# A hybrid decoder layer on one core: the last quarter of the output projection taken token tile by token tile

### Which function is being tuned?

```python
mixed = jnp.concatenate([y_lru, y_att], axis=-1)
x = x + rms_norm(jnp.einsum("bte,ed->btd", mixed, w_out[l]), norm_mix_post[l])
hm = rms_norm(x, norm_mlp_pre[l])
act = jnp.square(jax.nn.relu(jnp.einsum("btd,df->btf", hm, w_up[l])))
x = x + rms_norm(jnp.einsum("btf,fd->btd", act, w_down[l]), norm_mlp_post[l])
```

### Which lines change?

The first three quarters stay. In the last quarter (tokens 512 to 1023, columns 512 to 1023) all four weight pieces are held at once, pieces 0 and 1 in a free part of `xl`, pieces 2 and 3 in the weight buffers, and TensorE takes tiles 4 and 5, then all transposes of the first half, then tile 6, then tile 7, each over the whole contraction. The tiles of the second half are normalised in three groups (4 and 5, 6, 7), VectorE adds all four residuals, and the residual input is loaded when the second quarter is done. The second half's transposes go in two sets of two tiles, one behind each of the first two up banks, and their splits take 256 columns at a time. The core of the diff:

```diff
-        x_b = yacc[0]
-        hm_b = yacc[1]
+        x_b = sb("x_b", [P, KC, T], F32, at_x)
...
+        def tile_b(n):
+            return x_b[:, 2 * n:2 * n + 2, 0:HALF]
+        def late_out(j):
+            if j < 2:
+                return xl[:, 4 * j:4 * j + 2, 0:HALF], xl[:, 4 * j + 2:4 * j + 4, 0:HALF]
+            return halves(wh[j - 2][:, :]), halves(wl[j - 2][:, :])
+        late = [(0, 1), (2,), (3,)]
...
+            pool.wait_ge(out_bank, 2 * TT)
+            for n in range(TT // 2):
+                t = TT // 2 + n
+                pool.dma_start(tile_b(n), halves(x[0, P * t:P * t + P, :])).then_inc(x_back_late, 16)
+            for t in range(2):
+                pool.wait_ge(y_scaled, t + 1)
+                pool.wait_ge(x_back, 16 * 4)
+                hv = halves(h_sb[:, t, :])
+                nc.gpsimd.tensor_tensor(hv, hv, tile_a(x_a, t), ALU.add).then_inc(h_added, 1)
+            pool.wait_ge(tr_done, 32)
             for half in range(2):
-                if half == 1:
-                    pool.wait_ge(out_bank, 3 * TT)
-                    pool.dma_start(x_b[:, :, :], x[0, T // 2:T, :].rearrange("(t p) d -> p t d", p=P)
-                                   ).then_inc(x_back, 16)
-                for t in range(2):
-                    pool.wait_ge(y_scaled, 4 * half + t + 1)
-                    pool.wait_ge(x_back, 16 * (4 + half))
-                    hv = halves(h_sb[:, 4 * half + t, :])
-                    xv = halves(x_b[:, t, :]) if half else tile_a(x_a, t)
-                    nc.gpsimd.tensor_tensor(hv, hv, xv, ALU.add).then_inc(h_added, 1)
-            pool.wait_ge(h_done, 4)
-            pool.wait_ge(h_added, 4)
-            nc.gpsimd.memset(yacc[0][:, :, :], 0.0).then_inc(acc_zero, 1)
-            pool.wait_ge(tr_done, 32)
-            nc.gpsimd.memset(yacc[1][:, :, :], 0.0).then_inc(acc_zero, 1)
...
+            def first_half_transposes():
+                pe.wait_ge(hm_scaled, 4)
+                for k in range(KC):
+                    if k == 0:
+                        pe.wait_ge(y_copied, 12)
+                    elif k >= 4:
+                        pe.wait_ge(tr_lo, 16 + k - 3)
+                    transposes([hm_a[:, 2 * t + k // 4, HALF + P * (k % 4):HALF + P * (k % 4) + P] for t in range(4)],
+                               k % 4)
+            def late_transposes(n0):
+                for b in range(4):
+                    if n0 == 0 and b == 0:
+                        pe.wait_ge(y_copied, 16)
+                        pe.wait_ge(hm_scaled, 6)
+                    elif n0 == 2:
+                        pe.wait_ge(hm_scaled_v, 2)
+                        pe.wait_ge(tr_lo, 24 + 2 * b + 2)
+                    for k in (2 * b, 2 * b + 1):
+                        for n in (n0, n0 + 1):
+                            at = 2 * P * (k % 2) + P * (n - n0)
+                            mm = pe.transpose(bank(4 + b)[:, at:at + P],
+                                              tile_b(n)[:, k // 4, P * (k % 4):P * (k % 4) + P], ident[:, :])
+                    mm.then_inc(tr_done, 1)
+            def late_tiles(tiles, order):
+                for j in order:
+                    w_h, w_l = late_out(j)
+                    pe.wait_ge(w_lo, P_UP - 4 + j + 1)
+                    for n in tiles:
+                        tok = slice(P * (4 + n), P * (4 + n) + P)
+                        if j == order[0]:
+                            pe.wait_ge(y_copied, 4 + n + 1)
+                        for kk in range(2):
+                            k = mixed_slot(2 * j + kk)
+                            mm = mm3(pe, bank(4 + n), xh[:, k, tok], xl[:, k, tok], w_h[:, kk, :], w_l[:, kk, :],
+                                     j == order[0] and kk == 0, j == order[-1] and kk == 1)
+                        if j == order[-1]:
+                            mm.then_inc(out_bank, 1)
+                    if tiles == late[-1] and j >= 2:
+                        mm.then_inc(piece_used, 1)
...
+            late_tiles(late[0], (0, 1, 2, 3))
+            first_half_transposes()
+            late_tiles(late[1], (2, 3, 0, 1))
+            late_tiles(late[2], (2, 3, 0, 1))
...
-            pe.wait_ge(hm_scaled, 6)
-            pe.wait_ge(hm_scaled_v, 2)
-            for k in range(KC):
-                hm_transposes(1, k)
+                late_transposes(2 * cc)
             for cc in range(2):
-                feature_bank(cc, bank(2 * cc + 1), yh, yl, 1, 24).then_inc(up_done, 1)
+                feature_bank(cc, bank(2 * cc + 1), yh, yl, 1, 32).then_inc(up_done, 1)
...
+            def late_hi(j):
+                p = P_UP - 4 + j
+                if j < 2:
+                    act.wait_ge(out_bank, 2 * TT)
+                else:
+                    act.wait_ge(*used(p - 4))
+                act.wait_ge(raw_loaded[p % 2], 16 * (p // 2 + 1))
+                act.activation(late_out(j)[0], halves(raw[p % 2][:, :]), ACT.Copy).then_inc(w_hi, 1)
+            def late_highs(n0):
+                for k in range(KC):
+                    act.wait_ge(tr_done, 24 + 2 * n0 + k // 2 + 1)
+                    act.activation(yh[:, k, HALF + P * n0:HALF + P * n0 + 2 * P],
+                                   bank(4 + k // 2)[:, 2 * P * (k % 2):2 * P * (k % 2) + 2 * P], ACT.Copy,
+                                   scale=cols[:, C_GMLP + k:C_GMLP + k + 1]).then_inc(tr_hi, 1)
...
-            hi_early(p + 4)
+            late_hi(0)
+            late_hi(1)
             h_squares(0, (2, 3))
             roots(0, pre_var, pre_root)
             hm_tiles(0)
-            hi_early(p + 5)
+            late_hi(2)
             copies(2)
-            p = P_OUT + 12
-            hi_early(p + 2)
+            late_hi(3)
+            copies(3, (0, 1))
             for k in range(4):
                 split_hi(16 + k, yh, C_GMLP, k)
-            hi_early(p + 3)
+            late_root(0, post_var, post_root)
             for k in range(4, KC):
                 split_hi(16 + k, yh, C_GMLP, k % 4)
-            hi_early(p + 4)
-            copies(3)
-            roots(1, post_var, post_root)
-            hi_early(p + 5)
-            h_squares(1, range(4))
-            roots(1, pre_var, pre_root)
+            h_squares(1, (0, 1))
+            copies(3, (2,))
+            late_root(1, post_var, post_root)
+            late_root(0, pre_var, pre_root)
             hm_tiles(1)
-            for k in range(KC):
-                split_hi(24 + k, yh, C_GMLP, 4 + k % 4)
+            hi_early(P_UP)
+            hi_early(P_UP + 1)
+            h_squares(1, (2,))
+            copies(3, (3,))
+            late_root(1, pre_var, pre_root)
+            late_root(2, post_var, post_root)
+            h_squares(1, (3,))
+            late_root(2, pre_var, pre_root)
...
+            def late_sum(n):
+                post_norm(late_slice(n), n + 1)
+                for m in late[n]:
+                    t = 4 + m
+                    y_scale((t,))
+                    dve.wait_ge(x_back_late, 16 * 4)
                     dve.wait_ge(y_scaled, t + 1)
                     hv = halves(h_sb[:, t, :])
-                    xv = halves(x_b[:, n, :]) if half else tile_a(x_a, n)
-                    dve.tensor_tensor(hv, hv, xv, ALU.add).then_inc(h_done, 1)
-            def pre_norm(half):
-                sl = slice(4 * half, 4 * half + 4)
-                dve.wait_ge(h_squared, 4 * half + 4)
-                rsqrt_pre(mean_sq[:, 2, sl], var[:, sl], D, pre_var)
-                dve.wait_ge(pre_root, half + 1)
-                rsqrt_post(var[:, sl], root[:, sl], t1[:, sl], t2[:, sl], rstd[:, 2, sl], pre_rstd)
-                if half == 1:
-                    dve.wait_ge(pre_rstd, 2)
-                    for t in range(2, 4):
-                        dve.tensor_scalar(hm_b[:, t, :], h_sb[:, 4 + t, :], rstd[:, 2, 4 + t:5 + t], None,
-                                          ALU.mult).then_inc(hm_scaled_v, 1)
+                    dve.tensor_tensor(hv, hv, tile_b(m), ALU.add).then_inc(h_done, 1)
+            def late_scale(n):
+                dve.wait_ge(pre_rstd, n + 2)
+                for m in late[n]:
+                    t = 4 + m
+                    dve.tensor_scalar(tile_b(m), halves(h_sb[:, t, :]), rstd[:, 2, t:t + 1], None,
+                                      ALU.mult).then_inc(hm_scaled_v, 1)
+            def late_lo(j):
+                p = P_UP - 4 + j
+                w_h, w_l = late_out(j)
+                dve.wait_ge(w_hi, p + 1)
+                dve.tensor_tensor(w_l, halves(raw[p % 2][:, :]), w_h.bitcast(F32), ALU.subtract).then_inc(w_lo, 1)
+            def late_lows(n0):
+                for k in range(KC):
+                    c = slice(HALF + P * n0, HALF + P * n0 + 2 * P)
+                    dve.wait_ge(tr_hi, 24 + 4 * n0 + k - k % 2 + 2)
+                    dve.scalar_tensor_tensor(yl[:, k, c], bank(4 + k // 2)[:, 2 * P * (k % 2):2 * P * (k % 2) + 2 * P],
```

(180 more changed lines are left out.)

### What did one profiled run look like?

One profiled execution on the slowest core, in us unless ns is written; L12 is line 12 of the kernel. 1 busy time (PEld: TensorE's weight loads), 2 busy tenths in 40 slices (PEclk: granted clock), 3 DMA queues, 4 the chain that ended last, 5 costly groups with the idle time before them and its releaser, 6 DMA issues.

```text
span 1230.7 us, 13528 instructions
## 1 busy us (share of the span) xinstructions
PE 1165.4 (95%) x5232; PEld 939.8 (76%) x5232; DVE 624.8 (51%) x815; ACT 411.5 (33%) x679; POOL 56.3 (5%) x32
## 2 busy tenths in 40 slices
PE   3999999999978999689999999999999999999997
PEld 3888777777655787578888888888888888888885
DVE  5745664755654635554444445445444444444446
ACT  6443922545544336541211221221121122112122
POOL 0000000000020111310000000000000000000014
PEclk9999999999989999889999999999999999999999
DMA  5201232211200322211111210111011121101102
GB/s 197 69 34 34 103 103 79 59 35 38 64 2 1 139 101 85 104 58 45 52 52 35 68 51 28 58 51 51 34 61 41 34 68 51 51 35 52 52 37 118
DMA packets 20980, 74.71 MB, mean 61 GB/s; under 512 B 2720, under 2 KB 2848, under 8 KB 20816
## 3 DMA queue, kind: packets, MB, share of 16 engines
q1 hardware_dynamic: 17504, 63.45, 15.2%
q0 software_dynamic: 1616, 6.49, 1.5%
q10 hardware_dynamic: 1824, 4.29, 1.5%
HBM read 65.82 MB, written 4.19 MB: 57 GB/s over the span
## 4 chain that ended last, share of the span: by engine, by line
PE 56%; DVE 1%; ACT 1%; issue 0%; ACTq 0%
PE pair L295 19%; PE pair L296 19%; PE pair L297 18%; PE pair L424 1%; DVE yacc L1458 0%; ACT yacc L985 0%; ACT junk L979 0%; DVE h_sb L1462 0%; DVE yacc L1449 0%; ACT out_junk L1083 0%; DVE wl L1101 0%; ACT out_junk L1077 0%; DVE var L1108 0%; DVE relu L1389 0%; DVE xl L1393 0%
## 5 line engine op out<-in xcount | busy, mean ns | idle before, releaser
L295 PE MATMUL pair<-yh,wh 128*128 128x512 f32 x512 | 201.3, 393 | 10.8 <-DVE wl L1101 10.8
L1401 DVE TENSOR_TENSOR yacc<-yacc,pair 128x1024 f32<-128x1024 f32 x112 | 136.6, 1220 | 133.1 <-PE pair L297 133.1
L296 PE MATMUL pair<-yl,wh 128*128 128x512 f32 x512 | 200.9, 392 | 0.0
L297 PE MATMUL pair<-yh,wl 128*128 128x512 f32 x512 | 200.5, 392 | 0.0
L296 PE MATMUL pair<-wdl,xh 128*128 128x512 f32 x480 | 187.0, 390 | 0.0
L295 PE MATMUL pair<-wdh,xh 128*128 128x512 f32 x480 | 187.0, 390 | 0.0
L297 PE MATMUL pair<-wdh,xl 128*128 128x512 f32 x480 | 186.8, 389 | 0.0
L1389 DVE TENSOR_TENSOR relu<-relu 128x512 f32<-128x512 f32 x64 | 44.3, 692 | 217.2 <-ACT xh L1035 217.2
L763 ACT ACTIVATE wdh<-raw 128x1024 fp32r<-128x1024 f32 x30 | 30.3, 1054 | 279.7 <-PE pair L297 274.4
L1101 DVE TENSOR_TENSOR wl<-raw,wh 128x1024 fp32r<-128x1024 f32 x74 | 91.2, 1233 | 62.9 <-ACT wh L763 62.9
L295 PEld LDWEIGHTS pair<-yh,wh 128*128 128x128 f32 x512 | 97.1, 190 | 31.9 <-DVE wl L1101 7.1
(11 more groups left out here) (186 smaller groups left out, 1457.1 us busy)
## 6 DMA issues: line engine op xcount, KB each, us to landing
raw<-weights SPq DMA_DIRECT2D x104, 512.0 KB, 3.3
x_sb<-x SPq DMA_DIRECT2D x4, 1024.0 KB, 10.4
q_rot<-q_sb ACTq DMA_DIRECT2D x32, 128.0 KB, 2.3
out<-h_sb SPq DMA_DIRECT2D x7, 512.0 KB, 2.6
x_a<-x POOLq DMA_DIRECT2D x4, 512.0 KB, 5.8
yacc<-x POOLq DMA_DIRECT2D x1, 2048.0 KB, 8.2
cos_t<-rope POOLq DMA_DIRECT2D x1, 1024.0 KB, 5.1
gw_raw<-gate_weights POOLq DMA_DIRECT2D x1, 512.0 KB, 5.3
```

The source lines that it names most:

```text
L295: pe.matmul(o, a_hi, b_hi, start=first, stop=False)
L296: pe.matmul(o, a_hi, b_lo, start=False, stop=False)
L297: return pe.matmul(o, a_lo, b_hi, start=False, stop=last)
L1401: dve.tensor_tensor(y, y, pair[2 + t % 2][:, :], ALU.add).then_inc(y_added, 1)
```

### How long did it take before?

| what | value |
|---|---|
| median of three runs | 1229.89 us (1228.66 to 1230.06) |
| profiled execution, its own time | 1232.48 us |
| its span | 1230.7 us |
| TensorE busy | 1165.4 us, 95% of the span |
| VectorE busy | 624.8 us, 51% |
| ScalarE busy | 411.5 us, 33% |
| TensorE busy, 475 to 500 us | 22.93 of 25 us, granted clock 1.00 |
| TensorE busy, 500 to 510 us | 4.25 of 10 us, granted clock 0.90 |
| TensorE busy, 510 to 520 us | 7.53 of 10 us, granted clock 0.76 |
| TensorE busy, 520 to 530 us | 7.52 of 10 us, granted clock 0.66 |
| TensorE busy, 540 to 550 us | 5.98 of 10 us, granted clock 0.66 |

### What was predicted before the run?

TensorE was taken to set the pace around the change; old waits go, but waits of 5.4 and 10 us before two weights move the up banks' end from 540.0 to near 544: about 4 us slower, 1233.9 us, range 1229 to 1238.

### Did it help?

Run time went up by 0.62%.

The changed kernel took 1237.84 us (median of four runs, 1236.21 to 1240.25) against 1229.35 us for the kernel before (four runs, 1228.66 to 1230.06); the ratio is 1.0062, 95% interval 1.0032 to 1.0092: slower. The size is not known better than that, as runs of one and the same kernel lie several microseconds apart, and the shortest have the highest mean granted clock of TensorE, the longest the lowest: the kernel before ran from 1227.68 us (0.989) to 1237.51 us (0.979) there. At a like clock the two kernels can be told apart: in that second measurement, at 0.984 and 0.985, the five runs of the kernel before took 1231.43 to 1234.14 us and the six of the changed one 1236.06 to 1238.02 us.

What follows compares the result with a forecast made beforehand.

Steps and rivals of the forecast that it cites:

- The wait for piece 2: Last quarter: piece 2, split behind the first half's scaling, ready at 481.0 against TensorE's arrival at 475.7; wait 5.4 us.
- Piece 3: Last quarter's next weight stands behind 4.2 us of copies, ready at 486.3, so tiles 4 and 5 end near 489.
- Tiles 4 and 5 were to end near 489 us: Last quarter: with the weight behind the copies ready at 486.3, these tiles were to end near 489 us.
- The wait before the first up bank: First up weight waits in ScalarE's order for tiles 4 and 5's norm; split to 515.5, TensorE waits 10 us.
- The term that was mis-sized: After the 10 us wait: low-clock restart, four banks, two sets of transposes, about 2 us split waits, ending near 544.
- The sum for the stretch: End of the second half's up banks near 544 against 540.0 us; sum about 4 us slower, 1233.9 us.
- The way to the other side was that the chains on ScalarE and VectorE run 6 us shorter: Before the first up bank: up weight there by 509.5, ending near 1227.9 us; chance of faster 0.14.
- GpSimd adds of tiles 4 to 7: The change was said to take away these adds and the late residual load; no separate size given.

Runs made afterwards that it cites:

- second measurement: The changed kernel run once more with no edit, beside more runs of the kernel before: 1236.54 us, ratio to the kernel before 1.0033 (1.0020 to 1.0046).

### Why was the prediction right?

The prediction was about 4 us slower, 1233.9 us in a range of 1229 to 1238 us, with 0.66 for slower. Measured: 1237.84 us, ratio 1.0062, and 1.0033 on the second measurement, slower in both. The main cause of the slowdown is the order in which ScalarE and VectorE split two weights. The changed kernel takes the last quarter of the output projection token tile by token tile (tiles 4 and 5, then 6, then 7). Weight piece 2 of that quarter was split only behind the scaling of the first half of the tokens, and the first up weight only behind the norm of tiles 4 and 5. TensorE waited 5.3 us for the one and 10.0 us for the other. With the splits of pieces 2 and 3 moved ahead of the scaling alone, the stretch from the third quarter's end to the end of the fourth bank of the up projection fell from 74.6 us (mean of two traces) to 70.1 us; with the splits of the first two up weights moved ahead alone, to 70.4 us; with both, to 66.0 us, against 69.8 us in the one trace of the kernel before. The mechanism was forecast; that the time fell in the range was in part luck, as 1237.84 us is 0.16 us under its upper end and two of the four runs lie above it.

Point by point:

- The wait for piece 2, split only behind the first half's scaling, was put at 5.4 us (its own two times, 475.7 and 481.0 us, give 5.3): measured 5.26 us.
- Piece 3 was expected to stand behind 4.2 us of copies and to keep TensorE waiting until 486.3 us. It did stand there, but in the first of the two traces of the changed kernel TensorE did not wait for it: behind the wait for piece 2 its first twelve matmuls ran at the granted clock of 0.50, which is 1.2 GHz, until 484.3 us, when the piece was ready (482.95 plus 1.22 us). In the second trace it waited 0.70 us. Either way piece 3 sets the end of tiles 4 and 5, 19.0 and 18.9 us behind the third quarter's end in the two traces.
- Tiles 4 and 5 were to end near 489 us, and the first up weight to be there at 515.5 us. The third quarter ended 2.0 us earlier in the changed kernel's trace than in the one that the prediction was read from; with that taken off, 487 and 513.5 us, against 487.15 and 513.49 us measured.
- The wait before the first up bank was put at 10 us: measured 9.99 and 10.01 us in the two traces. It was read by adding one norm chain in VectorE's order, tile by tile, from durations of the kernel before.
- The term that was mis-sized is what follows: from the first up bank to the end of the fourth 28.5 us were expected, 28.8 and 29.8 us were measured. The split waits of about 2 us came out at 1.5 us. Behind the 10 us wait eleven starts of matmuls were 0.43 us apart in the first trace and six in the second, against 0.23 us later, which is the 1.0 us between the two traces.
- The sum for the stretch, 4 us, came out at 5.2 and 4.2 us. The step from there to a time, 4 us on the old median, missed by 3.9 us: the first measurement is 8.5 us over the old median, of which the traces show 4.2 to 5.2 us in the stretch. The second measurement gives 0.0033 of 1233.55 us, 4.1 us. Which stretch holds the remainder of the first difference is open; runs of one kernel differ by that much, and in the traces such differences arose before 400 us, ahead of what the change touches.
- The way to the other side was that the chains on ScalarE and VectorE run 6 us shorter, so that the up weight comes earlier, with 1227.9 us. That did not happen. What the experiments changed is the place of the splits, not the length of the chains: with both pairs of splits moved ahead the kernel took 1228.27 us, 0.9949 of the kernel before. That this is near 1227.9 us is chance, as the kernel before took 1229.89 us when the forecast was made and 1233.55 us beside this run.
- One reading was wrong without a bearing on the sum: the forecast speaks of GpSimd adds of tiles 4 to 7, but GpSimd added only tiles 4 and 5 in the kernel before, and VectorE 6 and 7.

What the change gained is also in the traces: TensorE's waits of 6.7 us for the second up weight and of 4.0 us for the normalised second half, which hung on two GpSimd adds (8.0 us together), are gone. What it gave back was larger.

The Trainium skill, "Trainium Architecture — The Big Picture", section "Inside one NeuronCore", says that each engine has its own instruction stream and that the engines meet only through semaphores. The traces agree: ScalarE sat idle for 4.0 us at 505 to 509 us in front of an instruction that waited, with the up weight's split behind it and TensorE idle.

### What carries over to other kernels?

When a stage is cut into finer pieces that are normalised one by one, list for each engine what now stands ahead of each weight's split in its program order: a split whose input and buffer are ready costs 2.3 us (1.0 us on ScalarE, 1.2 us on VectorE), but behind a chain of norms it held TensorE for 10 us. Put such splits into the idle gaps of the chain, and look for the next wait on the same chain before counting the whole wait as gain: taking away 10.0 us and 5.3 us of waits brought 4.2 and 4.4 us in the stretch. Judge a change of a few microseconds by the stretch that it touches, in more than one trace, when whole runs of one kernel scatter by more.

### What did the hardware show?

After the changed kernel's waits for weight piece 2 (5.3 us) and for the first up weight (10.0 us) TensorE's matmuls of 512 columns started 0.43 us apart, about a dozen of them in the first trace and about seven in the second, and then 0.23 us apart. Windows of the first trace around both waits show it (TensorE busy, its weight loads, VectorE, ScalarE and GpSimd busy in us, each with its count; then granted clock, DMA share, GB/s):

```profile
475.00:480.00 5.00, 0.96 (x2) 0.83 (x3) 1.23 (x1) 5.00 (x10) 0.00 (x0) 0.75 0.00 0
480.00:484.00 4.00, 4.00 (x11) 2.98 (x9) 1.05 (x1) 2.92 (x7) 0.00 (x0) 0.50 0.42 131
484.00:488.00 4.00, 4.00 (x22) 3.20 (x21) 0.17 (x1) 1.83 (x5) 0.00 (x0) 0.96 0.42 134
505.00:513.00 8.00, 0.00 (x0) 0.00 (x0) 4.45 (x11) 3.97 (x5) 0.00 (x0) 0.70 0.00 0
513.00:518.00 5.00, 4.51 (x11) 3.55 (x12) 3.63 (x10) 2.63 (x8) 0.00 (x0) 0.50 0.62 188
518.00:522.00 4.00, 4.00 (x21) 3.33 (x20) 3.38 (x12) 1.35 (x3) 0.00 (x0) 0.94 0.07 29
```

TensorE is busy throughout 480 to 484 us at a granted clock of 0.50, with 11 matmuls counted; in the kernel before the same 4 us, also of matmuls of 512 columns, count 20 at a clock of 1.00. The busy share does not tell the two apart, the clock does. After the 2.07 us wait of the kernel before the second gap was already 0.23 us. How long a wait was does not settle it alone: with the splits of pieces 2 and 3 moved ahead alone, a wait of 2.44 us was followed by a clock of 0.50 (487 to 489 us), and with both pairs moved, one of 2.52 us by 1.00 (484 to 488 us). The Trainium skill, "TensorE: Matmul & The Clock Gate", section "Wait — 56ns, not 53.3ns?", gives 426.7 ns from start to start for 512 columns at 1.2 GHz, which these traces bear out, and 215.7 ns at 2.4 GHz, where they show 227 ns (24 matmuls in 5.44 us); here the measured value counts.

The scatter of whole times was not expected: the kernel before, unchanged, took 1227.68 us at a mean granted clock of 0.989 and 1237.51 us at 0.979, a range more than twice the cost of the change.
